# Feed-forward: VectorE adds the down results as they come, with the last chunk's taps and product between the additions

### Which function is being tuned?

```python
D_MODEL = 2048; D_FF = 5632; FFN_CONV = 3

def causal_dwconv(x, w):          # y_t = sum_k w[k] * x_{t-K+1+k}
    ...

    # after the token mixer: x = x + merged @ w_o
    h = rmsnorm(x, g_ffn)
    u = causal_dwconv(h @ ffn_w_up, ffn_conv_w)            # (B, S, 2*D_FF)
    ff_gate, ff_val = u[..., :D_FF], u[..., D_FF:]
    x = x + (jax.nn.silu(ff_gate) * ff_val) @ ffn_w_down
    return rmsnorm(x, g_final)
```

### Which lines change?

VectorE's program alone is changed. In groups 1 to 9 the four taps and the product of the group's last chunk no longer stand ahead of the sixteen additions of the down block, but between them: a tap behind additions 1, 3, 5 and 7 (counted from 0) and the product behind addition 9. The taps and the product move into two helper functions with the same waits and operands. The order of the first three chunks, of groups 0 and 10, and of all other engines stays.

```diff
@@ -1116,31 +1116,41 @@
             for k in range(KC):
                 wo_norm(2, k)
 
+            def up_tap(u, s, wi):
+
+                tap, pc = 1 - s, P_FCW + (u if wi == 0 else NFC + u) * 3
+                sh = 2 - tap
+                dve.wait_ge(raw_out, 2 * u + wi + 1)
+                dve.wait_ge(acc_out, 2 * u + wi + 1)
+                if s:
+                    dve.wait_ge(utap_done, 4 * u + wi + 1)
+                dve.scalar_tensor_tensor(out=acc[wi][:, HALO:W], in0=upr[wi][:, HALO - sh:W - sh],
+                                         scalar=colp(pc + tap), in1=acc[wi][:, HALO:W], op0=ALU.mult,
+                                         op1=ALU.add).then_inc(utap_done, 1)
+
+            def up_gate(u):
+                G, cl = u // FG, u % FG
+                dve.wait_ge(silu_done, u + 1)
+                dve.wait_ge(utap_done, 4 * u + 4)
+                if G >= 2 and cl == 0:
+                    dve.wait_ge(result, RESULT_NO[("dn", G - 2, KC - 1)])
+                if u == 0:
+
+                    dve.wait_ge(result, RESULT_NO[("wo", NG - 1, KC - 1)])
+                dve.tensor_tensor(out=gated[G % 2][:, cl, :], in0=sgf[:, HALO:W], in1=acc[1][:, HALO:W],
+                                  op=ALU.mult).then_inc(gated_done, 1)
+
             for G in range(NGRP):
-                for cl in range(FG):
+                down = 1 <= G < NGRP - 1
+                for cl in range(FG - 1 if down else FG):
                     u = G * FG + cl
-                    for s, tap in enumerate((1, 0)):
-                        sh = 2 - tap
+                    for s in range(2):
                         for wi in range(2):
-                            pc = P_FCW + (u if wi == 0 else NFC + u) * 3
-                            dve.wait_ge(raw_out, 2 * u + wi + 1)
-                            dve.wait_ge(acc_out, 2 * u + wi + 1)
-                            if s:
-                                dve.wait_ge(utap_done, 4 * u + wi + 1)
-                            dve.scalar_tensor_tensor(out=acc[wi][:, HALO:W], in0=upr[wi][:, HALO - sh:W - sh],
-                                                     scalar=colp(pc + tap), in1=acc[wi][:, HALO:W], op0=ALU.mult,
-                                                     op1=ALU.add).then_inc(utap_done, 1)
-                    dve.wait_ge(silu_done, u + 1)
-                    dve.wait_ge(utap_done, 4 * u + 4)
-                    if G >= 2 and cl == 0:
-                        dve.wait_ge(result, RESULT_NO[("dn", G - 2, KC - 1)])
-                    if u == 0:
-
-                        dve.wait_ge(result, RESULT_NO[("wo", NG - 1, KC - 1)])
-                    dve.tensor_tensor(out=gated[G % 2][:, cl, :], in0=sgf[:, HALO:W], in1=acc[1][:, HALO:W],
-                                      op=ALU.mult).then_inc(gated_done, 1)
-                if 1 <= G < NGRP - 1:
-                    H = G - 1
+                            up_tap(u, s, wi)
+                    up_gate(u)
+                if down:
+
+                    H, u = G - 1, G * FG + FG - 1
                     for m in range(KC):
                         d0 = dn_pair(m)
                         dve.wait_ge(result, RESULT_NO[("dn", H, m)])
@@ -1148,6 +1158,12 @@
                             dve.wait_ge(dn_added, 16 * (H - 1) + m + 1)
                         dst = xr[:, m, HALO:W].rearrange("p (b n) -> p b n", b=2)
                         dve.tensor_tensor(out=dst, in0=ps[:, d0:d0 + 2, :], in1=dst, op=ALU.add).then_inc(dn_added, 1)
+                        if m in (1, 3):
+                            up_tap(u, 0, m // 2)
+                        elif m in (5, 7):
+                            up_tap(u, 1, (m - 4) // 2)
+                        elif m == 9:
+                            up_gate(u)
 
             def fin_diag(tb):
                 dve.wait_ge(frms_done, tb + 1)
```

### What did one profiled run look like?

One profiled execution on the slowest core, in us unless ns is written; L12 is line 12 of the kernel. 1 busy time (PEld: TensorE's weight loads), 2 busy tenths in 40 slices (PEclk: granted clock), 3 DMA queues, 4 the chain that ended last, 5 costly groups with the idle time before them and its releaser, 6 DMA issues.

```text
span 2107.3 us, 30435 instructions; the slowest of 8 cores (2094.2 to 2107.3 us)
## 1 busy us (share of the span) xinstructions
PE 1901.6 (90%) x11660; PEld 1153.0 (55%) x11732; DVE 1064.5 (51%) x1206; ACT 749.1 (36%) x843; POOL 114.1 (5%) x196
## 2 busy tenths in 40 slices
PE   0768889897997999999996999999999999999987
PEld 0434444443554666666664665565565655655566
DVE  3537778788663111111363455535545456455447
ACT  3349678576774000000221332131221312313233
POOL 0000000000000000000000000000000000000025
PEclk9988999998999999999997999999999999999998
DMA  9975853324544345434654344254343533534404
GB/s 241 239 196 146 160 133 100 61 40 69 82 70 87 61 70 91 79 63 67 142 110 86 73 80 80 41 100 80 61 81 67 92 64 59 101 65 76 80 1 161
DMA packets 41709, 197.83 MB, mean 94 GB/s; under 512 B 3936, under 2 KB 18528, under 8 KB 20832
## 3 DMA queue, kind: packets, MB, share of 16 engines
q0 software_dynamic: 19008, 136.85, 37.8%
q1 hardware_dynamic: 22560, 59.05, 8.9%
HBM read 324.33 MB, written 8.39 MB: 158 GB/s over the span
## 4 chain that ended last, share of the span: by engine, by line
PE 70%; DVE 12%; ACT 7%; issue 5%; DMA 4%; SPq 1%; DVEq 0%; ACTq 0%; POOLq 0%
PE ps L582 28%; PE ps L361 16%; PE ps L602 12%; PE ps L535 4%; PE ps L399 3%; DVE xc L969 3%; PE ps L431 3%; PE ps L633 2%; DMA xs<-xmT 2%; DVE rr L1040 2%; DMA xm<-xmT 1%; DMA xt<-xw 1%; ACT xc L715 1%; SPq L1252 1%; DVE ii L1033 1%
## 5 line engine op out<-in xcount | busy, mean ns | idle before, releaser
L582 PE MATMUL ps<-h2T,slab 128*128 128x342 bf16 x4128 | 600.6, 307 | 0.0
L582 PEld LDWEIGHTS ps<-h2T,slab 128*128 128x128 bf16 x4128 | 399.9, 97 | 200.5 <-issue 2.9
L399 PE MATMUL ps<-hT,slab 128*128 128x342 bf16 (+1 forms) x1456 | 238.7, 321 | 32.4 <-DVE zT L934 19.9
L602 PE MATMUL ps<-gated,slab 128*128 128x512 bf16 x1125 | 250.3, 381 | 17.9 <-DVE xr L1150 16.5
L1130 DVE SCALAR_TENSOR_TENSOR acv<-upv,par_s,acv 128x1024 f32<-128x1024 f32 x88 | 112.8, 1282 | 247.9 <-ACT acv L854 247.9
L361 PE MATMUL ps<-hT,slab 128*128 128x342 bf16 x1536 | 230.5, 308 | 0.0
L399 PEld LDWEIGHTS ps<-hT,slab 128*128 128x128 bf16 x1456 | 145.9, 101 | 127.5 <-issue 45.7
L602 PEld LDWEIGHTS ps<-gated,slab 128*128 128x128 bf16 x1152 | 112.5, 98 | 154.5 <-issue 22.9
L1150 DVE TENSOR_TENSOR xr<-ps,xr 128x1024 f32<-128x1024 f32 x144 | 172.1, 1220 | 42.3 <-PE ps L602 42.1
L361 PEld LDWEIGHTS ps<-hT,slab 128*128 128x128 bf16 x1536 | 149.5, 97 | 75.8
L1130 DVE SCALAR_TENSOR_TENSOR acg<-upg,par_s,acg 128x1024 f32<-128x1024 f32 x88 | 112.8, 1282 | 133.2 <-ACT acg L854 133.2
(11 more groups left out here) (130 smaller groups left out, 1829.7 us busy)
## 6 DMA issues: line engine op xcount, KB each, us to landing
slab<-w_up POOLq DMA_DIRECT2D x44, 1024.0 KB, 8.0
slab<-w_inp POOLq DMA_DIRECT2D x36, 1024.0 KB, 11.6
xt<-xw SPq DMA_DIRECT2D x24, 1024.0 KB, 11.6
slab<-w_dn POOLq DMA_DIRECT2D x22, 1024.0 KB, 9.3
xT<-xpT POOLq DMA_DIRECT2D x12, 1024.0 KB, 20.7
xm<-xmT SPq DMA_DIRECT2D x16, 514.0 KB, 21.4
xs<-xmT SPq DMA_DIRECT2D x48, 171.0 KB, 3.5
wst<-w_lx SPq DMA_DIRECT2D x8, 1024.0 KB, 17.2
```

The source lines that it names most:

```text
L399: last = pe.matmul(ps[:, bk, 0:c1 - c0], lhsT=wv[:, k, w0:w0 + 128], rhs=hT[:, k, c0:c1], start=(k == 0), stop=(k == KC - 1))
L582: last = pe.matmul(ps[:, 3 * wi + g, 0:GW], lhsT=wv[:, k, wi * 128:wi * 128 + 128], rhs=h2T[:, g, k, :], start=(k == 0), stop=(k == KC - 1))
L602: last = pe.matmul(ps[:, d0 + nb, :], lhsT=wd[cl // 2][:, cl % 2, m * 128:(m + 1) * 128], rhs=gated[H % 2][:, cl, nb * 512:(nb + 1) * 512] ...
```

### How fast was the old version?

| | before |
|---|---|
| median of 3 runs (lowest to highest) | 2108.17 us (2105.93 to 2111.11) |
| profiled execution: its time, span of the slowest core (6) | 2108.9 us, 2107.3 us |
| spans of the 8 cores | 2094.2 to 2107.3 us |
| mean granted TensorE clock of the cores | 0.974 to 0.979 |
| busy on core 6: TensorE, VectorE, ScalarE, GpSimd | 90%, 51%, 36%, 5% |
| chain of waits, share of the span | TensorE 70%, VectorE 12%, ScalarE 7%, issue 5%, DMA 4% |
| its largest lines | L582 (up) 28%, L361 16%, L602 (down) 12% |
| the nine down blocks | between 1252 and 1968 us of core 6 |

### Faster or slower?

The edit saved 0.86% of the run time.

| | before | after |
|---|---|---|
| median (lowest to highest) | 2108.17 us (2105.93 to 2111.11) | 2089.51 us (2086.02 to 2092.13) |
| ratio of the two, 95% interval | | 0.9914 (0.9899 to 0.9929) |
| profiled execution: its time, span of its slowest core | 2108.9, 2107.3 us (core 6) | 2086.0, 2084.4 us (core 7) |
| first to last down matmul (start to start), all cores | 712.1 to 713.8 us | 693.9 to 694.2 us |

The kernel is 18.1 us faster by the ratio (2108.17 x 0.0086, the interval gives 15.0 to 21.3 us), against 16.5 us predicted; the measured median lies inside the range. The last row of the table shows that the gain comes from the stage of the nine down blocks: 18 to 20 us shorter on every core, in one execution of each kernel.

What follows compares the result with a forecast made beforehand. TensorE was taken to set the pace where the change acts, waiting 16.5 us on the additions over nine down blocks. Removing it all gave 2108.2 - 16.5 = 2091.7 us, range 2087.5 to 2097.0.

Steps and rivals of the forecast that it cites:

- TensorE sets the pace in a down block, and a wait of 16.5 us on the additions would go: Nine down blocks: TensorE fills eight PSUM banks, then stands 1.80 us until the first addition; 16.5 us in all.
- The 1.71 us per result: Down block: TensorE's time per result, 27.4 us for sixteen, against at most 26.0 us of VectorE work.
- The whole wait goes and no new one comes: Down blocks and next up block: additions begin near 1510, all 16.5 us vanish, no new wait appears; 2091.7 us.
- the first addition's end: Down block, new order: first addition ends near 1511.2, against 1515.0 when TensorE wants that pair.
- the backlog gone by the fourteenth result: Down block: VectorE has caught up by the fourteenth result, so the next up block starts as before.
- The product's end some 1.3 us behind the eleventh result: Down block: VectorE's worst lag, product ending near 1528.6, while TensorE has over 5 us of slack.
- the granted clock: Down stage, 720 us: without pauses the clock falls from 1.00 to 0.977, losing 16.6 us; within 0.3% had 0.04.

### Why was the prediction right, and which term was short?

**The main cause.** The kernel is 18.1 us faster (15.0 to 21.3) because TensorE no longer stands still once in each of the nine down blocks, waiting for the first addition to give back a pair of PSUM banks. On a core whose clock did not fall, the stage from the first to the last down matmul went from 712.1 to 694.1 us, and its pauses were 17.9 us. With the change the same stage took 693.9 to 694.2 us on all eight cores. Three kernels show that it is VectorE's work ahead of an addition that makes the pause. With the taps of the last chunk cut to 32 positions and the old order kept, the pauses were gone but for 0.26 us in the ninth block, the stage took at most 694.4 us, and the kernel took 0.9927 (0.9912 to 0.9942) of the time before. With one product more ahead of the additions, each pause grew by 1.21 us, and the ratio was 1.0097 (1.0077 to 1.0117). With two additions first and then taps and product in one piece, the pause came back two results later, and the ratio was 1.0015 (1.0001 to 1.0028).

**TensorE sets the pace in a down block, and a wait of 16.5 us on the additions would go.** Right in kind, 1.4 us short in size. The profile's idle column measures a pause from the end of a matmul of 379 ns, but matmuls in a row start 216 ns apart, so a shown pause of 1.80 us is worth 1.96. Eight of these and the ninth of 2.24 are 17.9 us. The term should have been taken from start to start: a block took 29.6 us before and 27.6 after. The 1.71 us per result came from a row that lacks one of 32 matmuls; it is 1.73, which changes nothing.

**The whole wait goes and no new one comes.** Right. The prediction laid VectorE's operations out in the new order and found the first addition's end about 3.1 us after the block's first matmul (measured 3.3), the product's end at 20.5 (measured 20.0), and the backlog gone by the fourteenth result (measured: with the thirteenth addition). The product's end some 1.3 us behind the eleventh result does not follow from the prediction's own figures, which give 1.7 (1528.6 less 1508.13 and eleven times 1.71); measured it was 1.0, and TensorE had room for either. The later product delayed nothing: with all sixteen additions ahead of the taps and the product, a still later product, the ratio was 0.9902 (0.9883 to 0.9922), and TensorE waited for VectorE in no block.

**What the prediction left out: the interleaving is not what brings the gain.** It gave the new order the credit as a whole. The run with all additions first has a gain that can't be told from that of the change. The fine order is one of two orders run that let every addition end before TensorE wants its pair. Two additions first and then a piece of 6 us is not one of them, although its first addition starts as early: the stage took 714.9 to 716.9 us.

**The strongest case against, the granted clock.** The prediction feared that without the nine pauses the clock would leave 1.00, and priced that at 16.6 us. It did not: the clock is 1.00 over the stage on all eight cores after. The sign was the other way, and this is the term that the prediction left at nothing. TensorE had been busy without a break before each pause, and the clock fell behind some of the pauses: behind 0 of 64 pauses of 1.80 us and 4 of 8 pauses of 2.08 us in the kernel before, and behind 55 of 72 pauses of 3.0 to 3.3 us with the extra product. Each fall cost about 1.7 us. Removing the pauses removed that too, 1.7 us on the four cores that had it (713.8 against 712.1 us for the stage). The measured median lies 2.2 us below the 2091.7 predicted, of which 1.4 are the pauses' true size; the range, made wide for the clock elsewhere in the kernel, held it.

### What carries over to other kernels?

When one engine frees the buffers of another, count the buffers in time: with four pairs and 1.73 us per result, each addition has about 5.2 us from its result to its end. What is left beside the addition itself (1.2 us), by this estimate 4.0 us, is the room for other work right behind an addition that kept pace. Pieces of one tap or the product (1.2 us) between the additions fitted and one of 6.2 us did not; nothing between was tried. Ahead of the first addition, where the work began 2.5 us after the block's first matmul, 3.0 us just fitted, and 5.0 us cost a pause of 1.96. Move such a piece behind the burst if the next stage gives it room, or cut it in pieces that fit; an early start of the first addition alone was worth nothing. The Trainium skill, "Perfetto Trace Analysis", section "Optimization Strategy", reads the same gap repeating on the engine that should be saturated as a possible lack of PSUM for the next tile; here the gap repeated nine times at the same place, the banks were all taken, and it went without one bank more, by freeing them earlier.

Price a repeated pause from the start of one matmul to the start of the next, and not by the idle column alone.

### What was not expected of the hardware?

A pause of TensorE can cost half to three quarters of its own length again within the same block (1.69 us behind pauses of 3.17 and of 2.24 us, start to start). With pauses of 3.0 us in an otherwise unbroken row of matmuls, the kernel took 20.4 us more, where the longer pauses alone made 10.9. After 55 of 72 such pauses the granted clock of the next few microseconds was partly at the lower level, 1.2 GHz (0.68 as the mean of 5.4 us), and 96 matmuls took 22.57 us instead of 20.88. As the idle column shows them, pauses of 1.80 and 1.90 us never did this (0 of 72), pauses of 1.96 us 7 times in 56, pauses of 2.08 and 2.24 us 6 times in 16. In one kernel pauses of equal length on one core were followed by either, so the length alone does not decide; what else does stays open. The Trainium skill, "TensorE: Matmul & The Clock Gate", section "HAM oscillation — how this bites in real kernels", describes a kernel in which the wait for a DMA ahead of each burst of matmuls throttles the clock anew, every time. The runs here agree in kind, with pauses that came from bank pairs, but not every pause did it (55 of 72 at 3.0 us and more).
